# Seven-product blocks from block 5 and block 8 of the two feed-forwards, and a new order of work at eight seams

### Which function is being tuned?

```python
def _swiglu(h, w1, w2):
    a, b = jnp.split(h @ w1, 2, axis=-1)
    return (jax.nn.silu(a) * b) @ w2
...
def _layer(x, mod, rope, S0f, S0b, g_norm, w_ffn1_in, w_ffn1_out, w_in, decay_logit, g_ret, w_ret_br,
           g_sg, b_sg, w_sp, b_sp, w_sg_br, w_out, w_ffn2_in, w_ffn2_out):
    mo = lambda i: mod[:, i][:, None, :]
    hh = _rms(x, g_norm[0]) * (1 + mo(1)) + mo(0)
    x = x + 0.5 * mo(2) * _rms(_swiglu(hh, w_ffn1_in, w_ffn1_out), g_norm[1])
    hh = _rms(x, g_norm[2]) * (1 + mo(4)) + mo(3)
    y, Sf, Sb = _mixer(hh, rope, S0f, S0b, w_in, decay_logit, g_ret, w_ret_br, g_sg, b_sg, w_sp, b_sp, w_sg_br, w_out)
    x = x + mo(5) * _rms(y, g_norm[3])
    hh = _rms(x, g_norm[4]) * (1 + mo(7)) + mo(6)
    x = x + 0.5 * mo(8) * _rms(_swiglu(hh, w_ffn2_in, w_ffn2_out), g_norm[5])
    return x, Sf, Sb
```

### What does the change do?

The two feed-forwards start seven products at block 5 and block 8 instead of 8 and 11. The third tile of the first one is made right after the first two tiles of five blocks, with the modulation row 2, its `ada` matmuls and the `tab` step between; the eight activation sums are spread over five blocks. In the second one the third tile goes with blocks 4 to 7 and 0 to 3, with a sum at each. Around the mixer two outer products and one `vs` step change places, the halves of a two-bank step wait for their banks one by one, and two steps get other banks. Before the output pairs the fourth weight sum is a step of its own, and the first sum waits for the first half of the weights' last reader. The last pair has its own order of products and of VectorE operations.

```diff
-FIRST7 = {0: 8, 2: 11}
+FIRST7 = {0: 5, 2: 8}
...
-    for i, (j, t) in enumerate([(j, 0) for j in range(5)] + [(j, 1) for j in range(5)] + [(j, t) for j in range(5, 8) for t in range(2)]):
+    for i, (j, t) in enumerate([(j, 0) for j in range(5)] + [(j, 1) for j in range(5)]):
...
-        if i == 10:
-            for q in range(4):
-                on("mod", 0, 2, q)
-            on("tab")
-        if i == 12:
+    for q in range(4):
+        on("mod", 0, 2, q)
+    on("ada", 2)
+    on("tab")
+    for j in range(FIRST7[0]):
+        if j == 0:
+            on("tsum", 0, 0, 0)
+            on("tsum", 0, 0, 1)
+        on("hid", 0, j, 2)
+        if j == 1:
             on("rs")
-        if i == 13:
-            on("ada", 2)
-    for j in range(8):
-        on("hid", 0, j, 2)
-        on("tsum", 0, j // 4, j % 4)
-        if j >= 6:
+        for i in ((2,), (3,), (4, 5), (6,), (7,))[j]:
+            on("tsum", 0, i // 4, i % 4)
+        if j >= 3:
             on("ssum", 0, j + 2)
...
+    on("UB", 0)
     on("g", 0, 0)
-    on("UB", 0)
...
-            if i == last + 2:
-                on("vs", G, first)
...
+            if i == last + 2:
+                on("vs", G, first)
...
-    for j in range(7):
-        if j < 4:
-            on("W", 1, 8 + j)
-        if 2 <= j < 6:
-            on("sq", 2, 6 + j)
-            on("pre", 2, 6 + j)
-        if j < 4:
-            on("post", 1, 8 + j)
-        on("hid", 2, 4 + j, 0)
-        if j >= 3:
-            on("T", 2, 5 + j)
-        if j == 6:
+    for i in range(8):
+        if i < 4:
+            on("W", 1, 8 + i)
+        if 1 <= i < 5:
+            on("sq", 2, 7 + i)
+            on("pre", 2, 7 + i)
+        if i < 4:
+            on("post", 1, 8 + i)
+        if i in (2, 3, 4, 6):
+            on("T", 2, 11 if i == 6 else 6 + i)
+        if i == 6:
             for q in range(4):
                 on("mod", 2, 2, q)
-        on("hid", 2, 4 + j, 1)
-    for i, j in enumerate([4 + i for i in range(7)] + [0, 1, 2, 3]):
+        on("hid", 2, 4 + i // 2, i % 2)
+    for i, j in enumerate([4, 5, 6, 7, 0, 1, 2, 3]):
         on("hid", 2, j, 2)
-        if i >= 3:
-            on("tsum", 2, (i - 3) // 4, (i - 3) % 4)
-        if i >= 9:
+        on("tsum", 2, i // 4, i % 4)
+        if i >= 6:
             on("ssum", 2, i + 2)
...
+    for s in range(11):
+        on("bt4", s)
     on("post", 2, 1)
...
             def toks2(group, wname, cidx, last, *frees, at=None):
-                b, before = banks.take2(group, *frees) if at is None else banks.give(at, 2, group, *frees)
+                if at is None:
+                    at = (banks.i + banks.i % 2) % 8
+                    banks.i += banks.i % 2 + 2
                 for half in range(2):
-                    toks(group, b + half, before, wname + (half,), cidx, last, half == 1)
+                    b, before = banks.give(at + half, 1, group, *frees)
+                    toks(group, b, before, wname + (half,), cidx, last, half == 1)
+                banks.place[group] = at
...
-                if n == 0:
+                if n in (0, PAIRS - 1):
                     second()
                 product(by, fy, S(1), Tb(1), lambda k: [("hs", n, 1), ("bt", 1, k)], True, ("yP5", n))
                 product(bx, (), S(2), Tb(2), lambda k: [("hs", n, 2), ("bt", 2, k), ("yr1", n)], False, ("yP6", n))
-                product(by, (), S(4), B(3), lambda k: [("hs", n, 4), ("yr5", n)], False, ("yP3", n))
+                third = lambda: product(by, (), S(4), B(3), lambda k: [("hs", n, 4), ("yr5", n)], False, ("yP3", n))
+                if n < PAIRS - 1:
+                    third()
                 product(bx, (), H(cb, 0), Tb(3), lambda k: [("hs", n, 3), ("bt", 3, k), ("yr2", n)], False, ("yP7", n))
+                if n == PAIRS - 1:
+                    third()
+                elif n:
+                    second()
                 if n:
-                    second()
                     fourth(n)
...
-                outer(("uf_ps", cidx), cidx, ("kfw", cidx), *banks.give(4, 2, ("uf_ps", cidx), ("Sf", cidx)))
+                outer(("uf_ps", cidx), cidx, ("kfw", cidx), *banks.give(0 if cidx == chunks(G)[-1] else 4, 2, ("uf_ps", cidx), ("Sf", cidx)))
...
-                b, before = banks.give(0, 2, ("o_ps", cidx), ("normed", cidx))
+                b, before = banks.give(4 if cidx == chunks(G)[-1] - 1 else 0, 2, ("o_ps", cidx), ("normed", cidx))
...
-                    for x in m.need("dve", ("bt", 3, s), ("y_ps", 2, 1)):
+                    for x in m.need("dve", ("bt", 3, s), ("y_first", 2, 1)):
...
+            def yp_last(n, add):
...
+                add(t1_(n, 0), by64(Z), "yc11", ("yP2", n), ("yr1", n))
+                gained(t1[:, 0:512], t1[:, 0:512], lo, ("yg11",), ("post_ssq", 2, ca), ("yc11", n))
+                add(r5_(n), X, "yc22", ("yP7", n), ("yr5", n))
+                gained(r5_(n), r5_(n), hi, ("yg22",), ("ysq22", n), ("yc22", n))
+                add(t1_(n, 1), by64(Y), "yc12", ("yP3", n), ("yr2", n))
+                gained(t1[:, 512:1024], t1[:, 512:1024], hi, ("yg12",), ("ysq12", n), ("yc12", n))
+                onto(xa, t1[:], ra, ("yg11",), ("yg12",), ("post_rstd", 2, ca), ("ld_x", 2, ca), done=[("x", 2, ca)])
+                gained(qd32, X, lo, ("yg21",), ("yP4", n), ("post_ssq", 2, cb), ("x_half", n - 1, 0))
+                onto(xc[:, 0:512], qd32, rc, ("yg21",), ("post_rstd", 2, cb), ("ld_x", 2, cb), done=[("y_read", 2, cb), ("x_half", n, 0)])
+                onto(xc[:, 512:1024], r5_(n), rc, ("yg22",), done=[("y_half", n), ("x_half", n, 1), ("x", 2, cb)])
```

More of the change, by code:

```diff
@@ L529, in bsum_, with by64, t1_ @@
             return buf[:, 512 * (k % 4):512 * (k % 4) + 512]
+        def by64(ap):
+            return ap.rearrange("p (a q) -> p a q", q=64)
+        def t1_(n, half=None):
+            rows = slice(0, 16) if half is None else slice(8 * half, 8 * half + 8)
+            buf = hidden.bitcast(F32)[:, 0:16, 0:64] if n % 2 else by64(t1[:])
+            return buf[:, rows, :]
         def r5_(n):
@@ L818, in y_mm @@
                     names.append(("y_ps", L, cidx))
+                if (L, cidx, kk, half) == (2, 1, 10, 1):
+                    names.append(("y_first", 2, 1))
                 o = (kk % 2 if L == 0 else kk // 11) * 1024 + half * 512
@@ L1115, in yp @@
                 X, Y = ps[:, banks.at(("yX", n)), :], ps[:, banks.at(("yY", n)), :]
-                prev = [("x", 2, ca - 2)]
+                prev = [("y_ps", 2, 0)] if n == 1 else [("x", 2, rows_of(n - 2)[0] if n else 0)]
+                last = n == PAIRS - 1
                 def copy(out, src, done, *ready):
@@ L1125, in square @@
                         a.wait_ge(*w)
-                    a.activation(out=junk[:, half * 512:(half + 1) * 512], in_=src, func=AF.Square, scale=1.0 / 32, accum_out=ssq[:, col:col + 1]).then_inc(*m.up("act_tile", done))
+                    out = junk[:, half * 512:(half + 1) * 512]
+                    a.activation(out=by64(out) if len(src.shape) == 3 else out, in_=src, func=AF.Square, scale=1.0 / 32, accum_out=ssq[:, col:col + 1]).then_inc(*m.up("act_tile", done))
                     junk_by[0] = done
-                copy(t1[:, 0:512], X, "yr1", ("yP1", n), *prev)
+                copy(t1_(n, 0), by64(X), "yr1", ("yP1", n), *prev)
                 copy(r5_(n), Y, "yr5", ("yP5", n), ("hhi", 2, steps7(2) - 1), *([("x", 2, cb - 4)] if n > 1 else []))
[L1131 to L1134, removed]
+                copy(t1_(n, 1), by64(X), "yr2", ("yP6", n), *prev)
+                square11 = lambda: square(t1_(n, 0), 0, 60 + ca, ("post_ssq", 2, ca), ("yc11", n))
+                square12 = lambda: square(t1_(n, 1), 1, ca, ("ysq12", n), ("yc12", n))
+                square22 = lambda: square(r5_(n), 1, cb, ("ysq22", n), ("yc22", n))
+                for sq_ in (square11, square22, square12) if last else (square12, square22, square11):
+                    sq_()
                 square(X, 0, 60 + cb, ("post_ssq", 2, cb), ("yP4", n))
@@ L1149, in seven @@
             def seven(L, n):
-                plain = [("hid", L, 7 if L == 0 else 3, 2), junk_by[0]] if n < 2 else []
+                plain = [("hid", L, FIRST7[0] - 1 if L == 0 else 3, 2), junk_by[0]] if n < 2 else []
                 x, y_ = ps[:, banks.at(("X", L, n)), 0:384], ps[:, banks.at(("Y", L, n)), 0:384]
@@ L1424, in bt, with bt4 @@
                 v.tensor_tensor(out=bsum_(2, s), in0=bsum_(3, s), in1=w[:, 0:512], op=ALU.add).then_inc(*m.up("dve_tile", ("bt", 2, s)))
+            def bt4(s):
+                w = Wt[slots.num[("w2", 2, s)] % NSLOT]
                 for x in m.need("dve", ("bt", 2, s), ("st_row", 8)):
@@ L1461, in yp @@
                 X, Y, Z = (ps[:, banks.at((nm, n)), :] for nm in ("yX", "yY", "yZ"))
+                xa, xc = xb[:, ca % 4, :], xb[:, cb % 4, :]
                 if n + 1 < PAIRS:
                     hs(n + 1)
-                    hs34(n + 1)
+                    if n:
+                        hs34(n + 1)
```

(39 more changed lines are left out.)

### Where does the old version spend its time?

How to read it: one execution, slowest core, us unless ns; L and a number is a source line. 1 busy time by engine, 2 the same in 40 slices (tenths; PEclk the granted TensorE clock), 3 DMA queues, 4 the chain that set the end, 5 groups by cost and what they waited for, 6 DMA issues and landing times.

```text
span 1221.6 us, 19217 instructions; the slowest of 8 cores (1213.3 to 1221.6 us)
## 1 busy us (share of the span) xinstructions
PE 1136.7 (93%) x6349; PEld 579.8 (47%) x6442; DVE 710.9 (58%) x1272; ACT 452.4 (37%) x771; POOL 307.5 (25%) x459
## 2 busy tenths in 40 slices
PE   1689999999999989899999999889999999999996
PEld 1344466654444545545444454444444446664443
DVE  0335577762343889758756576557434346777764
ACT  2344244541322536632233263452123224451222
POOL 3310333321113024422323242322112022430022
PEclk9989999999999999999999999999999999999999
DMA  9990976843339752428996579477994393733342
GB/s 179 204 205 23 151 123 105 170 70 113 104 106 195 204 114 65 82 58 128 181 174 105 105 209 186 100 137 135 173 181 110 81 153 64 124 67 88 104 138 87
DMA packets 44017, 155.72 MB, mean 127 GB/s; under 512 B 5624, under 2 KB 5904, under 8 KB 43920
## 3 DMA queue, kind: packets, MB, share of 16 engines
q0 software_dynamic: 27312, 97.66, 49.1%
q1 hardware_dynamic: 14880, 50.53, 12.8%
q10 hardware_dynamic: 1728, 6.29, 1.3%
HBM read 226.93 MB, written 25.19 MB: 206 GB/s over the span
## 4 chain that ended last, share of the span: by engine, by line
PE 80%; DVE 7%; DMA 5%; issue 3%; ACT 3%; POOL 1%; SPq 0%; ACTq 0%; DVEq 0%; POOLq 0%
PE ps L654 78%; DMA sb_W<-w_all 3%; DMA sb_U<-x_in 2%; PE ps L745 1%; DVE sb_Sb L1590 1%; ACT sb_xn L1216 1%; DVE sb_Sa L1590 0%; PE ps L915 0%; DVE sb_hT L1391 0%; ACT sb_U L1197 0%; ACT sb_Sfbf L1208 0%; DVE sb_bn L1627 0%; DVE sb_U L1414 0%; DVE sb_bn L1657 0%; ACT sb_U L1192 0%
## 5 line engine op out<-in xcount | busy, mean ns | idle before, releaser
L654 PE MATMUL ps<-sb_hT,sb_W 128*128 128x512 bf16 (+1 forms) x1911 | 410.7, 366 | 12.4 <-DMA sb_W<-w_all 7.6
L654 PEld LDWEIGHTS ps<-sb_hT,sb_W 128*128 128x128 bf16 x1948 | 189.3, 99 | 203.9 <-issue 22.0
L654 PE MATMUL ps<-sb_W,sb_U 128*128 128x512 bf16 x898 | 201.2, 379 | 1.1
L654 PE MATMUL ps<-sb_W,sb_hT 128*128 128x512 bf16 x747 | 171.4, 384 | 9.0 <-DVE sb_U L1414 5.0
L1782 POOL DMA_DIRECT2D sb_W<-w_all x186 | 103.3, 560 | 290.9 <-PE ps L654 275.4
L654 PEld LDWEIGHTS ps<-sb_W,sb_U 128*128 128x128 bf16 x918 | 89.2, 98 | 105.2
L654 PEld LDWEIGHTS ps<-sb_W,sb_hT 128*128 128x128 bf16 x768 | 74.8, 99 | 95.6 <-issue 13.6
L654 PE MATMUL ps<-sb_U,sb_W 128*128 128x512 bf16 (+1 forms) x503 | 111.6, 368 | 1.1 <-DVE sb_W L1679 0.6
L1790 POOL TENSOR_SCALAR sb_ssq<-sb_ssq 128x1 f32<-128x1 f32 x72 | 21.9, 305 | 307.8 <-ACT sb_junk L1110 123.4
L1414 DVE TENSOR_TENSOR sb_U<-sb_tmp,ps 128x512 bf16<-128x512 f32 x57 | 38.9, 685 | 86.7 <-PE ps L654 70.2
L654 PEld LDWEIGHTS ps<-sb_U,sb_W 128*128 128x128 bf16 x512 | 49.9, 98 | 56.3 <-issue 1.4
(11 more groups left out here) (259 smaller groups left out, 1519.5 us busy)
## 6 DMA issues: line engine op xcount, KB each, us to landing
sb_W<-w_all POOLq DMA_DIRECT2D x186, 512.0 KB, 13.0
xs<-sb_xb SPq DMA_DIRECT2D x24, 512.0 KB, 3.0
sb_xb<-xs SPq DMA_DIRECT2D x24, 512.0 KB, 4.8
sb_U<-x_in SPq DMA_DIRECT2D x12, 512.0 KB, 18.4
sb_xb<-x_in SPq DMA_DIRECT2D x12, 512.0 KB, 4.2
y_out<-sb_xb SPq DMA_DIRECT2D x11, 512.0 KB, 3.6
st_out<-sb_Sb ACTq DMA_DIRECT2D x6, 512.0 KB, 9.9
st_out<-sb_Sa ACTq DMA_DIRECT2D x5, 512.0 KB, 7.8
```

What stands on the lines that cost most here:

```text
L654: ins = pe.matmul(out, lhsT=lhsT, rhs=rhs, start=start, stop=stop, skip_group_check=again)
```

### How long did it take before?

| | |
|---|---|
| time, three runs | 1220.65, 1297.14, 1392.20 us |
| profiled execution, time | 1223.2 us |
| its span, slowest core (core 4) | 1221.6 us |
| spans of the eight cores | 1213.3 to 1221.6 us |
| TensorE (matmul) busy | 1136.7 us, 93% |
| VectorE busy | 710.9 us, 58% |
| ScalarE busy | 452.4 us, 37% |
| GpSimd busy | 307.5 us, 25% |
| chain that ended last | PE 80%, DVE 7%, DMA 5%, issue 3%, ACT 3% |

### Faster or slower?

Change in run time: -1.5%.

| | before | changed |
|---|---|---|
| time, median of all runs | 1222.03 us (5 runs) | 1202.62 us (5 runs) |
| lowest run | 1220.35 us | 1202.36 us |
| ratio, with its 95% interval | | 0.9853 (0.9834 to 0.9872) |
| span of the profiled execution, slowest core | 1221.6 us | 1201.1 us |
| spans of the eight cores | 1213.3 to 1221.6 us | 1195.0 to 1201.1 us |

The change saves 1.5%, about 18 us.

The account below looks back on a forecast made before the run. TensorE, streaming matmul columns back to back in both feed-forwards, was taken as the bound; 9.6 + 3 + 1.5 + 2.5 = 16.6 us off the lowest run, 1220.65 us, gave 1204 us, 1195 to 1216 in 8 of 10 cases.

Parts of the forecast that it names:

- Three blocks moved to seven products in each feed-forward: Both feed-forwards: a plain block takes 10.5 us, one of seven products at most 8.9; six blocks save 9.6 us.
- Eight sums of 0.95 us hide behind five blocks of 3.5 us: First feed-forward's shorter third tile: some 8 us of VectorE sums fit, with evictions, behind 17.5 us on TensorE.
- The mixer's waits give 3 us: New order and banks take perhaps 3 us of TensorE's 5.0 us wait for the gated retention rows.
- A wait costs its length: Seams: unstated assumption in pricing TensorE's waits of 5.0 and 1.6 us, with no clock loss added.
- The split of the fourth sum gives 1.5 us: Last weights: splitting the fourth sum takes most of TensorE's 1.6 us wait for their differences, 1.5 us.
- The tail gives 2.5 us: After TensorE's last matmul: two operations after the scale instead of four, and GpSimd undisturbed, save about 2.5 us.
- The way to the other side: Both feed-forwards: late sums and weights or filler stall TensorE, clock loss costs over 20 us, ending at 1226; no separate chance.

### Why the sum came true and its terms did not

The prediction was 1204 us and the time is 1202.6 us, but the 16.6 us that it added up came from other places than it said. **The main cause of the gain is the mixer, 15 us:** with both feed-forwards put back to their old blocks and order, and the rest of the change kept, the kernel took 1203.4 us, ratio 0.9855, the same as the whole change (0.9853). Between points that both traces share, the mixer came out 15.1 us shorter of 18.7.

- *Three blocks moved to seven products in each feed-forward, 1.6 us each, 9.6 us in all.* This step failed, in its size and in its place. The size: in the changed kernel a plain block is 48 matmuls from 64.21 to 74.57 us, 10.36 us, and two product steps are 2 x 4.55 = 9.10 us, so a block gives 1.26 us and six give 7.6. The prediction had divided a piece of the chain that ended last (98.10 us, 628 matmuls) by 22 steps, but 22 steps of 28 matmuls and the 32 of a modulation row are 648: the piece did not hold them all. The place: the second feed-forward gave 4.3 us between the same two points in both traces (3.8 from the blocks, and a wait of 0.36 us gone). The first gave nothing: from its last transposes to its first output product it took 185.7 us in the mean of the cores, against 180.7 before, and so lost 5.0 us.
- *Eight sums of 0.95 us hide behind five blocks of 3.5 us; it fits.* It did not. The prediction counted the sums and the evictions and left out what the same stretch also holds on VectorE: the retention tables, 2.57 us of waiting for modulation row 2's table in front of them, and 2.15 us for the step that makes C. VectorE had no idle time from 101.7 to 117.7 us, ScalarE could not start the next hidden block until the tables were made, and TensorE waited 6.0 us on core 4 and 4.8 us on core 0. On five of the eight cores its clock then fell to half for 3.4 or 6.8 us. With the first feed-forward alone put back, the kernel took 1198.7 us, 3.9 us less, and the stage 180.6 to 180.8 us again. With the modulation row and the step that makes C moved among the products the waits were 3.8 us and the stage 181.3 to 181.5 us on a die where the changed kernel's order took 183.9 us in the mean; none of the waits left was for a sum of the activations. So the part that was left out made most of the loss there (2.5 of 3.2 us), and even without it the three blocks gained nothing.
- *The mixer's waits give 3 us.* This is the term that was mis-sized most: 15 us. The prediction had the wait for the gated rows in its rows (5.0 us) and took 3 of it, and passed over the 5.0 us on VectorE's read of a hidden block's bank, 2.7 us for the normed rows and 2.6 us for banks that VectorE's rotation reads. From the first read of the first feed-forward's output to the first read of the mixer's output for group ii the changed kernel needs 605.1 us. With the wait for both banks at once put back this was 610.5 us, 5.4 us more (the whole kernel took 1206.7 us, 4.1 us more). With the moved steps and old banks put back it was 614.8 us on core 4, 9.7 us more (by the ratios of the whole kernel, 0.9912 against 0.9853, 7.2 us). Together that is the 15 us between these points, and 11 us by the times of the whole kernel, whose intervals are 2 to 4 us wide to either side.
- *A wait costs its length.* The terms were reckoned so, and the clock was left out. On core 4 the two waits of 2.5 us before the transposes were each followed by 3.4 us at half clock, and with the old banks put back both stretches came again on that core. One such stretch costs 1.7 us: 606.8 us on the one core of the changed kernel that had it in the mixer, 605.1 us on the seven others. But this is a small part of the 15 us. A core of the kernel before whose clock was full through the whole mixer needed 618.7 us, so 13.6 us are waits alone. And the lowered clock does not follow from those two waits: before, it stood behind the first on two of eight cores and behind the second on five, and with both feed-forwards put back and the mixer as changed it stood at 812 to 818 us on six of the eight cores, where the longest wait near it was 1.2 us.
- *The split of the fourth sum gives 1.5 us.* From the first read of the second feed-forward's output to the last matmul the gain is 2.1 us (94.1 to 92.0). The size is about right; which of the changes in this stage gave it was not tried.
- *The tail gives 2.5 us.* It gave 0.2 us. VectorE's work behind the last matmul fell from 6.9 to 5.4 us, and the last of the three stores (512, 256 and 256 KB) landed 7.5 us behind the last matmul instead of 8.9. What took this back comes after the last landing: to the end of the span are 1.0 us before and 2.3 us after (1.8 to 2.3 us in the six edits of the changed kernel). SyncE is done 0.1 us behind the landing in both, and the next thing on record is GpSimd's last semaphore instruction, 0.7 us later before and 2.0 us later after. What holds it up is not shown. A store of 256 KB took 2.1 us from issue to landing in the one and 2.0 us in the other. The Trainium skill, "DMA: Bandwidth & Descriptors", section "Anatomy of one DMA", has about 2.0 us fixed for a transfer on GpSimd's path, and the bytes at 436 GB/s on top, which makes an estimated 2.6 us for 256 KB; these stores go by SyncE and took 0.5 us less.
- *The way to the other side, TensorE stalling at the shortened third tile and losing its full clock, over 20 us in both feed-forwards.* The mechanism is the one that came, in the first feed-forward only, and it cost some 8.8 us (3.8 us forgone and 5.0 us lost). No row stood behind the 20 us.

That the total was close is luck. The two large errors, 12 us too little for the mixer and some 10 us too much for the feed-forwards' blocks (9.8 in the first, 0.5 in the second), had opposite signs, beside 2.3 us too much for the tail, 0.6 us too little for the output stage, and an opening that came 2.7 us earlier in the profiled run of the changed kernel by chance.

### What carries over to other kernels?

A gain in columns is worth its arithmetic only if what hides behind the stage that shrinks still fits: list everything that the other engines do in that stretch, waits on a DMA ahead of it too, and not only the part that the diff moves. Add up all the waits of the bounding engine stage by stage before pricing a reordering, and count a wait after which the granted clock falls at more than its length, but compare such stretches on all cores before giving them to one wait. Where a step writes two PSUM banks in turn, let it wait for them in turn: one small edit gave 4 to 5 us here, as much as three blocks of fewer columns. Before reading busy time off a page, see that it has as many matmuls as weight loads.

### What did the runs show of the hardware?

- The same wait is not always followed by the same clock. In the kernel before a wait of 2.5 us on TensorE in each retention loop was followed by 3.4 us at half clock on two of eight cores in the first loop and on five in the second. With both feed-forwards put back, six of eight cores had such a stretch at 812 to 818 us, where waits of 0.6 and 1.2 us stood, and in the changed kernel one of eight, with the same waits. A stretch of 3.4 us cost 1.7 us (606.8 against 605.1 us).
- In the first feed-forward of the changed kernel, where single waits on core 4 were 2.2 us at most but five came within 15 us, the half clock lasted 6.8 us on core 4, and 3.4 or 6.8 us on four others.
- A third granted level, 0.81, stood for 15.2 us on cores 4 and 5 of the changed kernel and for 4.7 us on cores 2 and 3, with TensorE busy throughout, and on the second chip it stood on all four cores of one die in stretches of 3.5 to 8.9 us; there the kernel before took 1226.0 us instead of 1220.6. The Trainium skill, "TensorE: Matmul & The Clock Gate", section "Seeing it yourself", has a limiter that takes a die to 13/16 of its clock, which is 0.81, soon after a third core of it runs dense matmuls, and holds it there while the load lasts. The level agrees. Its extent and duration don't: on the first chip it came on two cores of each die, and here all cores ran dense matmuls for 1.1 ms, and core 4 of the changed kernel was at 0.81 for 15.2 us of that.
